# Recurrent chunks in 64x64 quarters, early compression weights, and transposes left out in the experts

**Profile.** The page is one execution under the profiler, slowest core; times in us unless marked ns, Lnnn a source line. Parts: engine busy times, 40 slices in busy tenths (PEclk is TensorE's granted clock), DMA queues, the critical chain, the costliest instruction groups (busy, mean ns, idle before and its releaser), DMA issues. The chain is left out here.

```text
span 3495.3 us, 54553 instructions
## 1 busy us (share of the span) xinstructions
PE 3130.6 (90%) x20773; PEld 2560.2 (73%) x20774; DVE 1681.7 (48%) x3884; ACT 701.4 (20%) x1489; POOL 343.6 (10%) x467
## 2 busy tenths in 40 slices
PE   7967999898989899879769999999999999999995
PEld 4545444346757475664469999999999999999985
DVE  3414877425464646444744544444444444443321
ACT  2213554312222222211211111111111111111000
POOL 0000000002112020210211000000110111010100
PEclk9985999999889898879879999999999999999998
DMA  3010000100000000006169999899899998887741
GB/s 115 0 50 12 1 1 1 33 18 1 19 1 1 19 1 19 1 34 237 49 219 301 305 303 299 287 299 300 275 289 304 300 292 272 285 265 246 240 139 29
DMA packets 389401, 512.26 MB, mean 147 GB/s; under 512 B 20472, under 2 KB 300696, under 8 KB 389272
## 3 DMA queue, kind: packets, MB, share of 16 engines
q1 hardware_dynamic: 368984, 441.21, 38.3%
q0 software_dynamic: 18848, 64.53, 7.1%
q10 hardware_dynamic: 1440, 4.74, 0.4%
HBM read 472.39 MB, written 38.04 MB: 146 GB/s over the span
## 5 line engine op out<-in xcount | busy, mean ns | idle before, releaser
L517 PE MATMUL x_PU<-x_hT,w 128*128 128x128 f32 (+5 forms) x8192 | 1016.1, 287 | 38.7 <-issue 38.7
L517 PEld LDWEIGHTS x_PU<-x_hT,w 128*128 128x128 f32 x8192 | 1002.5, 193 | 53.3 <-issue 46.3
L550 PE MATMUL x_PY<-x_act_T,x_w 128*128 128x128 f32 (+5 forms) x4096 | 519.4, 285 | 0.0
L550 PEld LDWEIGHTS x_PY<-x_act_T,x_w 128*128 128x128 f32 x4096 | 502.8, 191 | 3.1
L658 DVE TENSOR_SCALAR x_glu<-x_PU,x_bias 128x256 f32<-128x256 f32 x256 | 123.8, 484 | 527.3 <-PE x_PU L517 527.3
L630 ACT ACTIVATE x_sig<-x_glu 128x256 f32<-128x256 f32 x256 | 106.7, 417 | 1324.7 <-DVE x_glu L658 1324.7
L675 DVE TENSOR_SCALAR x_yT<-x_PY,x_bias 128x256 f32<-128x256 f32 x256 | 112.2, 480 | 382.1 <-PE x_PY L550 382.1
L731 POOL DMA_INDIRECT out_rows<-x_ysb,x_idx_out x54 | 86.9, 1610 | 1406.5 <-DVE x_ysb L687 1283.8
L1694 PE MATMUL f_PX<-xnT,f_W 128*128 128x512 f32 x384 | 171.3, 605 | 5.6 <-DMA f_W<-in_w_in 5.6
L1694 PEld LDWEIGHTS f_PX<-xnT,f_W 128*128 128x128 f32 x384 | 74.3, 195 | 99.7 <-issue 93.3
L921 PE MATMUL p_PP<-w_nsa,xnT 128*128 128x512 f32 (+1 forms) x384 | 141.7, 529 | 3.0 <-ACT gates L962 1.5
(11 more groups left out here) (932 smaller groups left out, 4218.7 us busy)
## 6 DMA issues: line engine op xcount, KB each, us to landing
w<-in_moe_w SPq DMA_DIRECT2D x256, 1024.0 KB, 7.7
x_w<-in_moe_w SPq DMA_DIRECT2D x64, 2048.0 KB, 7.7
f_W<-in_w_in SPq DMA_DIRECT2D x12, 512.0 KB
w_nsa<-in_w_in SPq DMA_DIRECT2D x8, 652.0 KB, 13.4
yT<-in_x SPq DMA_DIRECT2D x8, 512.0 KB, 6.7
c_W<-in_nsa_cmp_w SPq DMA_DIRECT2D x2, 2048.0 KB
wout<-in_w_out SPq DMA_DIRECT2D x8, 512.0 KB, 10.7
x<-in_x ACTq DMA_DIRECT2D x8, 512.0 KB
```

Source lines behind the costliest of these rows:

```text
L517: last = nc.tensor.matmul(PU[:, c % 4, side, 0:N], w1[c // 2][:, k, side, (c % 2) * P:(c % 2 + 1) * P], hT[:, k, 0:N], start=(k == 0), sto ...
L550: last = nc.tensor.matmul(PY[:, pair % 2, c % 2, 0:N], w2[c // 4][:, k, (c % 4) * P:(c % 4 + 1) * P], act_T[:, k, 0:N], start=(k == 0), st ...
```

**Old kernel.**

| what | before |
|---|---|
| median of three runs | 3494.13 us |
| profiled execution, its time | 3497.14 us |
| profiled execution, its span | 3495.3 us |
| TensorE products busy (PE) | 3130.6 us, 90% |
| weight loads of TensorE (PEld) | 2560.2 us, 73% |
| VectorE (DVE) | 1681.7 us, 48% |
| ScalarE (ACT) | 701.4 us, 20% |
| GpSimd (POOL) | 343.6 us, 10% |
| mean granted TensorE clock | 0.929 |
| L504, turning gathered rows, 528 transposes | 70.3 us busy |

**Task.**

```python
def step(state, inp):                       # rwkv7_mix, per head, state 64x64
    r_t, w_t, k_t, v_t, av_t, bv_t = inp
    sa = jnp.einsum('bhij,bhj->bhi', state, av_t)
    state = state * w_t[:, :, None, :] + sa[..., :, None] * bv_t[..., None, :] + v_t[..., :, None] * k_t[..., None, :]
    y_t = jnp.einsum('bhij,bhj->bhi', state, r_t)
    return state, y_t
...
def compress(t, pe_i, w1_i, w2_i):          # nsa_mix, w1_i is 32 x 64 x 256
    blocks = t[:, blk_idx] + pe_i[None, None, :, None, :]
    hid = jax.nn.gelu(jnp.einsum('bnlkd,ldf->bnkf', blocks, w1_i))
    return jnp.einsum('bnkf,fd->bnkd', hid, w2_i)
...
def expert_block(args):                     # moe_ffn
    tok, g, e = args
    u = h_pad[tok] @ w1[e] + b1[e]
    glu = jnp.minimum(u[:, :D_FF], SWIGLU_LIMIT)
    lin = jnp.clip(u[:, D_FF:], -SWIGLU_LIMIT, SWIGLU_LIMIT)
    act = glu * jax.nn.sigmoid(SWIGLU_ALPHA * glu) * (lin + 1.0)
    return (act @ w2[e] + b2[e]) * g[:, None]
```

**Patch.** In the recurrent chunks the block-diagonal matrices are kept as two 64x64 blocks stacked on the partitions, so tiles of 128x128 become 128x64, and each product of 128x128 becomes one of 64x64 for each of the two chunks, on its own partitions. The output of a tile is split: the part that needs no state is computed in the maps stage and copied by ScalarE, the part with the state is added by VectorE. The copy of the map g moves from ScalarE to VectorE, and a second identity, ident2, is loaded. The compression weights are loaded during the attention projection, into the space of yT. In the experts of width 128 the transposes of the second half of the next expert are done only where its width is over 128.

```diff
+            def turn_second(n, N):
+                if N > P:
+                    turn(n, 1, True)
+                    return
+                with pe.If(known(following) > 0):
+                    turn(n, 1, True)
+                    pe.nop()
+                with pe.Else():
+                    pe.wait_ge(q["hT_copy"], n + 1)
+                    pe.wait_ge(q["gathered1"], 16 * n + 16)
+                    pe.sem_inc(q["turned1"], 1)
+                    pe.nop()
...
                     if c == 1 and ahead:
-                        turn(n + 1, 1, True)
+                        turn_second(n + 1, N)
...
+            for i in range(2):
+                sp.dma_start(T["yT"][:, 4 * i:4 * i + 4, :].rearrange("p a b -> p (a b)").rearrange("p (m f) -> p m f", m=16),
+                             T["nsa_cmp_w1"][0, i].rearrange("(m two) d f -> (two d) m f", two=2)).then_inc(q["p_w"], 16)
+            sp.wait_ge(q["p_w"], 16 * 2)
...
-        W1 = sb("c_W1", [P, 2, 16, CMP_H])
+        W1 = T["yT"][:, :, :].rearrange("p a b -> p (a b)").rearrange("p (i m f) -> p i m f", i=2, m=16)
...
-                sp.dma_start(W1[:, i, :, :], T["nsa_cmp_w1"][0, i].rearrange("(m two) d f -> (two d) m f", two=2)).then_inc(q["c_w"], 16)
...
-            pe.wait_ge(q["c_w"], 16 * 6)
+            pe.wait_ge(q["c_w"], 16 * 4)
...
-                "tk": sb("tk", [P, 2, 5, CH]), "HD": sb("HD", [P, CH]), "sc": sb("sc", [P, 2, 4, P]), "mt": sb("mt", [P, LEVELS, 2, P]),
-                "D": sb("D", [P, 2, P]), "Dt": sb("Dt", [P, 2, P]), "Ps": sb("Ps", [P, 2, P]),
+                "tk": sb("tk", [P, 2, 5, CH]), "HD": sb("HD", [P, CH]), "sc": sb("sc", [P, 2, 4, CH]),
+                "mt": sb("mt", [P, LEVELS, 2, CH]),
+                "D": sb("D", [P, 2, CH]), "Dt": sb("Dt", [P, 2, CH]), "Ps": sb("Ps", [P, 2, CH]),
...
-        maps = lambda B, c: B["DD"][:, 2 * P:3 * P] if c else B["S"][1][:, 0:P]
-        out = lambda B, hh: B["S"][1][:, 2 * P:2 * P + CH] if hh else B["DD"][:, 0:CH]
+        tiles = [(hh, c) for hh in range(2) for c in range(2)]
...
-                    last = nc.tensor.matmul(B["S"][0][rows(hh), P + c * CH:P + (c + 1) * CH], F["g"][rows(hh), t, c, :],
+                    last = nc.tensor.matmul(B["DD"][rows(hh), P + c * CH:P + (c + 1) * CH], F["g"][rows(hh), t, c, :],
...
-                    for hh in range(2):
-                        nc.tensor.matmul(B["S"][hh][:, 0:2 * P], F["bt"][rows(hh), tok], F["ar"][rows(hh), :, tok],
-                                         start=True, stop=True)
-                    for hh in range(2):
-                        nc.tensor.matmul(B["S"][hh][:, 2 * P:4 * P], F["kt"][rows(hh), tok], F["ar"][rows(hh), :, tok],
-                                         start=True, stop=True).then_inc(q["scored"], 1)
+                    for w, held in enumerate((F["bt"], F["kt"])):
+                        for c in range(2):
+                            for hh in range(2):
+                                last = nc.tensor.matmul(B["S"][hh][rows(c), w * P:(w + 1) * P], held[rows(hh), chunk(c)],
+                                                        F["ar"][rows(hh), :, chunk(c)], start=True, stop=True)
+                                if w and c:
+                                    last.then_inc(q["scored"], 1)
                 elif k == 2:
                     pe.wait_ge(q["d_first"], n + 1)
-                    for hh in range(2):
-                        last = nc.tensor.transpose(B["DD"][:, hh * P:(hh + 1) * P], Dt[:, hh, :], T["ident"][:, :])
+                    for hh, c in tiles:
+                        last = nc.tensor.matmul(B["DD"][rows(c), rows(hh)], Dt[rows(c), hh, :], R["ident2"][rows(c), :],
+                                                start=True, stop=True)
                     last.then_inc(q["d_turned"], 1)
                 elif k < 3 + 2 * LEVELS:
                     l, second = (k - 3) // 2, (k - 3) % 2
...
                         pe.wait_ge(q["levels"], LEVELS * n + l + 1)
                         if l == 0:
                             pe.wait_ge(q["turned_out"], n + 1)
-                        for hh in range(2):
-                            last = nc.tensor.matmul(B["X"][:, hh * P:(hh + 1) * P], B["mt"][:, l, hh, :], B["D"][:, hh, :],
-                                                    start=True, stop=True)
+                        for hh, c in tiles:
+                            last = nc.tensor.matmul(B["X"][rows(c), rows(hh)], B["mt"][rows(c), l, hh, :],
+                                                    B["D"][rows(c), hh, :], start=True, stop=True)
                         last.then_inc(q["p_done"], 1)
                     else:
                         pe.wait_ge(q["p_out"], LEVELS * n + l + 1)
...
                             pe.wait_ge(q["dt_ready"], LEVELS * n + l)
                         if l < LEVELS - 1:
 
-                            for hh in range(2):
-                                last = nc.tensor.matmul(B["X"][:, (2 + hh) * P:(3 + hh) * P], Dt[:, hh, :], B["Ps"][:, hh, :],
-                                                        start=True, stop=True)
+                            for hh, c in tiles:
+                                last = nc.tensor.matmul(B["X"][rows(c), P + hh * CH:P + (hh + 1) * CH], Dt[rows(c), hh, :],
+                                                        B["Ps"][rows(c), hh, :], start=True, stop=True)
                             last.then_inc(q["d_done"], 1)
-                        for hh in range(2):
-                            last = nc.tensor.matmul(B["DD"][:, hh * P:(hh + 1) * P], B["Ps"][:, hh, :], Dt[:, hh, :],
+                        for hh, c in tiles:
+                            last = nc.tensor.matmul(B["DD"][rows(c), rows(hh)], B["Ps"][rows(c), hh, :], Dt[rows(c), hh, :],
                                                     start=True, stop=True)
                         last.then_inc(q["dt_done"], 1)
...
                 elif k == K_MAPS:
                     pe.wait_ge(q["w_out"], n + 1)
-                    for hh in range(2):
-                        last = nc.tensor.matmul(B["S"][0][rows(hh), 0:P], WZ[:, hh, 0, :], sc[:, hh, 1, :], start=True, stop=True)
-                    last.then_inc(q["q_done"], 1)
                     for c in range(2):
-                        half = rows(c)
+                        half, bank = rows(c), B["S"][c]
                         for hh in range(2):
-                            nc.tensor.matmul(maps(B, c)[rows(hh), 0:CH], WZ[half, hh, 0, :], tk[half, hh, BE, :],
+                            nc.tensor.matmul(bank[rows(hh), 0:CH], WZ[half, hh, 0, :], sc[half, hh, 1, :], start=True, stop=True)
+                            nc.tensor.matmul(bank[rows(hh), CH:2 * CH], WZ[half, hh, 0, :], tk[half, hh, BE, :],
                                              start=True, stop=True)
-                            h = maps(B, c)[rows(hh), CH:2 * CH]
+                            h = bank[rows(hh), 2 * CH:3 * CH]
                             nc.tensor.matmul(h, tk[half, hh, BE, :], WZ[half, hh, 1, :], start=True, stop=False)
                             last = nc.tensor.matmul(h, tk[half, hh, KE, :], tk[half, hh, V, :], start=False, stop=True)
                         last.then_inc(q["q_done"], 1)
+                    for hh, c in tiles:
+                        o = B["X"][rows(c), 2 * P + hh * CH:2 * P + (hh + 1) * CH]
+                        nc.tensor.matmul(o, sc[rows(c), hh, 1, :], WZ[rows(c), hh, 1, :], start=True, stop=False)
+                        last = nc.tensor.matmul(o, sc[rows(c), hh, 3, :], tk[rows(c), hh, V, :], start=False, stop=True)
+                    last.then_inc(q["in_done"], 1)
                 elif k == K_STATE:
-                    pe.wait_ge(q["q_out"], n + 1)
-                    pe.wait_ge(q["g_out"], 2 * n + 2)
+                    pe.wait_ge(q["q_out"], 2 * n + 1)
                     pe.wait_ge(chain["state_added"], 2 * t + 1)
                     step(B, t, 0)
                 else:
+                    pe.wait_ge(q["q_out"], 2 * n + 2)
                     pe.wait_ge(chain["state_added"], 2 * t + 2)
                     if 2 * t + 1 < NCH - 1:
                         step(B, t, 1)
                         pe.wait_ge(q["h_added"], 2 * n + 2)
-                    for hh in range(2):
-                        o = out(B, hh)
-                        nc.tensor.matmul(o, sc[:, hh, 1, :], WZ[:, hh, 1, :], start=True, stop=False)
-                        nc.tensor.matmul(o, sc[:, hh, 3, :], tk[:, hh, V, :], start=False, stop=False)
-                        for c in range(2):
-                            last = nc.tensor.matmul(o[rows(c), :], F["qt"][rows(hh), t, rows(c)],
-                                                    ST[rows(hh), 2 * t + c, :], start=False, stop=True)
+                    for hh, c in tiles:
+                        last = nc.tensor.matmul(B["S"][hh][rows(c), 3 * CH:4 * CH], F["qt"][rows(hh), t, rows(c)],
```

(55 more changed lines are left out.)

21 lines of the change are left out of this document (11 added, 10 removed).

**Effect.** Change in run time: -6.1%.

The kernel after takes 3283.5 us, the median of four runs (3276.7 to 3285.3). On the same chip the kernel before took 3494.6 us. The ratio is 0.9391, with a 95% interval of 0.9374 to 0.9407, so 211 us are gone.

The account below looks back on a forecast made before the run. It took six product pairs and a chain of product, copy, product, addition to bound a level of the recurrent chunks. Gains of 88 + 48 + 16 + 13 + 4 = 169 us, less 14 us, gave 3340 us, range 3270 to 3405.

Parts of the forecast that it names:

- A level goes from 3.0 to 1.9 us, 88 us for 80 levels: Recurrent chunks: the chain of product, copy, product, addition takes 1.9 us a level for 3.0 us, 88 us over 80 levels.
- Quarter records add only 0.03 us where they lie on a diagonal: Level products: another 64x64 record adds some 0.03 us where quarters lie on a diagonal, eight records about 0.45 us with latency.
- The output products, moved ahead of the state, save 1.5 us a tile, 48 us: Outside the levels: most output products VectorE waits 2.83 us for move ahead of the state, 1.5 us for 32 tiles, 48 us.
- Score products and masks give 16 us: Recurrent chunks: smaller score products and masks give perhaps 1 us for each of 16 rounds, 16 us.
- 14 us are lost to handoffs and a lower granted clock of a TensorE that idles more: Taken off the summed gain: 14 us for extra handoffs and a lower granted clock of a TensorE that idles more.
- The early load gives 13 us: Compression: weights issued at 205.8 us, first used at 222.4 us; remaining small loads need perhaps 3 us, so 13 us go.
- The experts give 4 us: Experts: eight transposes drop out of each narrow one, but a branch comes in and TensorE leads; only 4 us counted.

**Why the prediction was right in its direction and short in its size.**

The main cause of the 211 us: in the recurrent chunks a group of TensorE's products (one step of a level, for one stream) in 64x64 quarters holds the engine for 0.24 us, and the block-diagonal 128x128 group held it for 0.44 us. With the quarters alone the kernel took 184 us less than the kernel before. With every level product of the changed kernel issued twice, a group was busy 0.64 us again, the levels behind the first lasted 2.9 to 3.0 us again, and 62 us came back. About 31 us of the gain go back to TensorE's clock: with nothing changed in the old kernel but a wait filled by products that nobody uses, it took 31 us less.

The forecast was 3340 us, 154 us less, in a range of 3270 to 3405; 3283.5 us lies inside. Point by point:

- *A level goes from 3.0 to 1.9 us, 88 us for 80 levels.* The size of a level was right, with 1.8 to 1.9 us. The count was too high: of the five levels of a round the first runs beside the scoring of the other stream, and doubling its products made that stretch only 0.2 us longer. The other four went from 11.5 to 7.3 us, 4.2 us a round and 68 us for 16 rounds. That TensorE's product groups bound these levels was shown by the doubled products: 62 us more, and 11.0 us for the four levels. With copies and additions alone at their old width it was 8.4 us and 17 us more. These two runs overlap, as 11.0 and the 0.5 us that are left make the old 11.5 us, so 62 and 17 are not to be added.
- *Quarter records add only 0.03 us where they lie on a diagonal.* The size was right and the reason was wrong. With the order changed so that four records in a row share a quarter, groups still started 0.23 us apart, and the kernel took only 11 us more.
- *The output products, moved ahead of the state, save 1.5 us a tile, 48 us.* This step failed. With them put back behind the state the kernel took 3278.5 us, not more than the 3283.5 us of the whole change. The term was read from one wait of VectorE, 2.83 us, and was counted for all 32 tiles. That wait was stream b's, with TensorE at 0.50 of its clock. In the same trace stream a's wait for the same products was 1.40 us at a clock of 1.00, and with the clock kept up stream b's was 1.61 us. As quarters the products take about half a microsecond in either stage. That the wait is now 0.28 us is the gain of the quarters and of the clock; the move by itself brought none in the changed kernel, and in the old one it was not tried.
- *Score products and masks give 16 us.* No run isolates this term. The stretch in which stream b is scored went from 5.4 to 2.6 us a round. With the clock kept up it is 4.2 us in the old kernel, and it holds the first level too.
- *14 us are lost to handoffs and a lower granted clock of a TensorE that idles more.* The clock went the other way, a miss of 45 us. In the kernel before TensorE stood still 2.0 us in three of the four rounds of a pair, and behind each of these 12 waits it worked at 0.50 for 3 to 7 us. With the waits filled the old kernel took 31 us less. In the changed kernel the wait is 1.3 us, a stretch at 0.50 follows one of the 12, and the mean clock over the chunks is 0.93 to 0.96 for 0.89 to 0.90. The forecast took a wait's price from its own length and not from the work behind it. The page "TensorE: Matmul & The Clock Gate" of the Trainium skill, section "HAM oscillation — how this bites in real kernels", describes a TensorE that falls to the lower clock at each wait of a loop and begins the next stretch of work slowly. This trace agrees, with 0.50 from 871.2 us on behind a wait of 2.0 us; the waits in the page's case are longer and for transfers, and here the shorter ones, for VectorE, were enough.
- *The early load gives 13 us.* Compression began its products 11.5 us earlier (222.4 to 210.9 us), and 10 us earlier than in the run that undid this part, so this was right to 3 us.
- *The experts give 4 us.* Too small. 104 transposes went, 13 groups of eight; a group takes 0.87 us on the timeline of the kernel before (2004.10 to 2004.97), 11 us in all. From the first to the last up-projection it was 7 us less than in the kernel before and 10 us less than in the changed kernel with every second half transposed again. The branch was not measured by itself.

The range was met partly by luck. The move brought nothing, but the stretches it was priced from became shorter by the quarters, and the loss of 14 us that was taken off was a gain of 31 us.

A round is the work on one tile of each stream, 16 in all. The stretches of one round of the first pair show where the gain lies (us; the second column is the old kernel with the waits filled, the last the changed kernel with its level products issued twice):

| stretch, by stream a | before | wait filled | after | doubled |
|---|---|---|---|---|
| transposes to the copy into k0a_D: scoring, first inverse, output of stream b | 7.90 | 6.44 | 3.76 | 3.76 |
| to the first addition: first level, scoring of stream b | 5.37 | 4.23 | 2.56 | 2.80 |
| to the last addition: four levels | 11.53 | 11.53 | 7.31 | 11.03 |
| to the next transposes: products behind the levels | 9.20 | 9.20 | 8.14 | 8.37 |
| sum | 34.00 | 31.40 | 21.77 | 25.96 |

With the clock kept up the quarters are worth 9.6 us in this round. If all 16 rounds are like it, that is an estimate of 154 us, and with the 31 us of the clock it comes to 185 us, beside the 184 us measured for the quarters alone.

What stays open: outside the four levels the round became 5.4 us shorter at the same clock, and no run tells how much of that the score products, the narrower masks, the first inverse, the first level and the output products have each. Ahead of the recurrent part, from the first product of compression to the first transpose, it was 580.5 us in the trace before and 575.4 us after. The change is not needed for that, as the old kernel with only the waits filled took 575.2 us there.

**What to carry to other kernels.**

Where products have zeros in half of their quarters and the waits around them show TensorE without idle time, cutting them into quarters pays even at twice as many instructions; narrower copies and additions come second. Before moving work off a chain, shorten it and look again: here the shorter work cost about the same in either stage. When a wait is priced, read it for each stream, read the granted clock of the stretch behind it too, and fill it once with products that nobody reads: one run shows what the wait costs beyond its length.

**What the runs showed that was not expected.**

- A record of 64x64 costs a quarter of one of 128x128, not half: groups of eight start 0.24 us apart (0.03 us a record), where groups of four of 128x128 started 0.44 us apart (882.99 to 883.43 us, 0.11 us a record), both at a granted clock of 1.00. This holds with the neighbours in different quarters or in one. The page "TensorE: Matmul & The Clock Gate" of the Trainium skill, section "Wait — 56ns, not 53.3ns?", gives the distance of two products at the full clock as the columns divided by 2.4 GHz and about 2.5 ns more. For 64 columns that is an estimate of 29 ns, and the 0.03 us agree. For 128 columns the page has 55.6 ns; the 0.11 us here are twice that. Each record here comes with a weight load of its own.
- The page "TensorEngine Tiling (Array Packing)" of the Trainium skill, section "Key Properties", says that different tiles of the array can work in parallel. In the run with the order changed the distance did not depend on it: groups started 0.23 us apart with four records in a row in one quarter, and 0.24 us with the quarters taking turns.
- Each of 12 waits of 2.0 us was followed by 3 to 7 us at the lower clock, and of the 12 waits of 1.3 us at the same place in the changed kernel one was; 31 us of 3493 hung on filling the waits of 2.0 us.
